# One transformer block on one core: the relative-position bias is expanded by a store and a load on GpSimd's queue instead of by an overlapping load on SP's

## The chip, the core and the metric

The kernel runs on one core of a Trainium2 chip. The core has five engines that run side by side: TensorE (PE, matrix products), VectorE (DVE), ScalarE (ACT), GpSimd (POOL) and SyncE (SP, which here only issues transfers). They share an on-chip memory, SBUF, of 128 rows (partitions); TensorE writes its results to PSUM. Transfers (DMAs) between device memory and SBUF are issued by SP, ACT or GpSimd and carried out by 16 DMA engines. Engines wait for each other by semaphores that the program sets and waits on. The metric is the time of one execution on the device, in microseconds (us).

## What is computed

One block over 512 tokens of width 1024: a norm, a mixer of three branches (attention in chunks, spatial gating, a gated recurrence), a projection, and a mixture of 16 experts. The change touches the attention bias, and the order of a few steps of the first norm. The part of the reference that matters:

```python
def chunked_rel_attention(q, k, v, rel_bias):
    ...
    scores = jnp.einsum('bcqhd,bckhd->bhcqk', q, k_band).astype(jnp.float32) * (A_HEAD_DIM ** -0.5)
    q_pos = A_LEFT_CHUNKS * CHUNK + jnp.arange(CHUNK)
    k_pos = jnp.arange(A_BAND)
    rel = jnp.clip(q_pos[:, None] - k_pos[None, :], -REL_CLIP, REL_CLIP) + REL_CLIP
    bias = rel_bias.astype(jnp.float32)[:, rel]
    ...
    scores = jnp.where(valid[None, None, :, None, :], scores + bias[None, :, None], -1e30)
    probs = jax.nn.softmax(scores, axis=-1).astype(v.dtype)
```

`rel_bias` has 8 heads with 257 values each. A query at position p and a key at position k get the value with index p − k + 128, held between 0 and 256. For a tile of 128 queries and the 256 keys next to it, each query row therefore reads the same list of values, shifted by one from row to row.

## The kernel before

**Weights.** TensorE works in float32 by three products (`three`): each weight block of 128 x 1024 values is loaded to one of four buffers `raw` (`load`, line 371), ScalarE copies it to `w_hi` (`split_hi`, line 330), and GpSimd subtracts to get `w_lo` (`split_lo`, line 342). TensorE waits for `w_lo` of a block (`lo_wait`) before its 24 matmuls (lines 946 to 948). Blocks are numbered: 0 to 3 hold the gating columns, 4 to 7 the values of the attention, 8 and up the rest, in a fixed order. The load of block b waits for the split of block b − 4; the ScalarE part of block b waits until TensorE has used block b − 4.

**The start.** SP issues the loads of x (four tiles of 128 tokens), of blocks 0 to 3 and of small tensors, then, as the splits free buffers, of blocks 4 to 7. ScalarE sums the squares of the tiles of x; DVE and GpSimd (`pow`, line 528) make the factor; DVE normalises each tile (line 1278); TensorE turns it (line 957); ScalarE writes `xn_hi` (line 651); DVE subtracts to `xn_lo` (`x_lo`, line 1268). TensorE starts tile t of block 0 when `xn_lo` of tile t is there. GpSimd splits blocks 0 to 2, sets a buffer to zero (line 533, for later zero stores by SP, which waits for `zero_done` ahead of block 8), and goes on with the splits of blocks 3 to 10.

**The bias.** ScalarE's queue loads the table (8 rows of 257 values) to the first 8 rows of `probs`. DVE repeats the last value up to 384 columns (line 1257). ScalarE's queue stores these 8 x 384 values, 12 KB, to `toep` in device memory (line 645). SP's queue loads `bias`, 128 rows x 8 heads x 256 columns, from it, row p starting one element later than row p − 1 (line 409). The columns of a row then run backwards in the key, so `bias_and_max` on DVE reads them with a step of −1 (line 1344). Where the distance is beyond the table, one column serves as a constant (line 1342). GpSimd writes −1e30 into a corner of `bias` (line 539), for keys of a later chunk, after the split of block 8. The first use of `bias` is the attention of the first pair of heads, from 98 us.

The numbers of lines are those of the profile of this kernel; the changed kernel has its own.

Of the kernel before, what the change touches and what calls it, by code (L numbers as in the profile page):

```python
# [22 lines left out]
F32 = mybir.dt.float32  # L23
# [3 lines left out]
ALU = mybir.AluOpType  # L27
# [3 lines left out]
P = 128  # L31
TOK = 512
NT = TOK // P
# [3 lines left out]
HEADS = 8  # L37
DH = AW // HEADS
CHUNK = 64
NPAIR = AW // P  # L40
CLIP = 128
# [7 lines left out]
NEG = -1e30  # L49
# [7 lines left out]
AHEAD = 3  # L57
# [4 lines left out]
B_PAIR = 8  # L62
# [32 lines left out]
def build(nc, a, out):  # L95

    slots = nc.dram_tensor("slots", [SLOT_TILES * P, D], F32, kind="Internal").ap()
    toep = nc.dram_tensor("toep", [HEADS, 3 * P], F32, kind="Internal").ap()

    w_in = a["w_in"][0]  # L100
    w_branch = a["w_branch"][0]
# [4 lines left out]
    with ctx:  # L106
        def sem(name):
            return ctx.enter_context(nc.semaphore(name))
# [4 lines left out]
        def sb(stack, name, shape, dt=F32):  # L113
            return stack.enter_context(nc.sbuf_tensor(name, shape, dt))
# [32 lines left out]
        with ExitStack() as s1:  # L147

            v_rows = sb(s1, "v_rows", [P, NT, AW])
            bias = sb(s1, "bias", [P, HEADS, 2 * P])  # L150
            qT = sb(s1, "qT", [P, 2, TOK])
            kT = sb(s1, "kT", [P, 2, TOK])
            probs = sb(s1, "probs", [P, 2, TOK])
# [70 lines left out]
        def y_hi(t):  # L224
# [6 lines left out]
        S = {n: sem(n) for n in (  # L231
            "x0_sq_done x0_stat x0_rstd x0_norm x0_turned xn_hi_done xn_done "
            "hi_act lo_pool lo_dve w_used taken "
            "ident_done consts_pool consts_dve zero_done zeros_stored "
            "g1_in chan_in diag_in sgu_in relb_in toep_filled toep_out bias_in bias_done route_in g2_in "
            "sgu_raw sguT_ps sguT_done mask_done sv_sq sv_stat sv_rstd sv_done sp_exp sp_done halved "
            "conv_done gates_ps gates_done "
            "decay_done mult_in mult_done u_done c_mid b_mid ch bh c_ready b_ready mix_ps "
            "scores_ps biased exped normed probsT_ps probsT_done out_ps a_hi a_ready "
# [112 lines left out]
        def pair_block(j, r):  # L352
            return B_PAIR + PER_PAIR * j + r
# [8 lines left out]
        def _(sp):  # L362
# [42 lines left out]
                                  a[w][0].rearrange("(c h) i j -> h i c j", h=2)[h]).then_inc(S["diag_in"], 16)  # L405
            for kp in range(4):
                load(B_V + kp, rows2(w_in, 2 * kp, V0), 2)
            sp.wait_ge(S["toep_out"], 16)
            sp.dma_start(bias[:, :, :], bass.AP(toep.tensor, 1, [[1, P], [3 * P, HEADS], [1, 2 * P]]))\
              .then_inc(S["bias_in"], 16)  # L410

            def cols(c0):
                return w_in[:, c0:c0 + P].rearrange("(k p) n -> p k n", p=P)
# [103 lines left out]
        def _(pool):  # L517
# [12 lines left out]
            for b in range(AHEAD):  # L530
                split_lo(pool, b)

            pool.memset(gate_buf[:, 0:2, :], 0.0).then_inc(S["zero_done"], 1)
            for b in range(AHEAD, B_PAIR + AHEAD):
                split_lo(pool, b)
                if b == B_PAIR:

                    pool.wait_ge(S["bias_in"], 16)
                    pool.memset(bias[0:CHUNK, :, 0:CHUNK], NEG).then_inc(S["bias_done"], 1)

                    pool.wait_ge(S["sguT_done"], 1)
                    pool.affine_select(out=sgu_wT[:, :, :], in_=sgu_wT[:, :, :], compare_op=ALU.is_ge, fill=0.0,
                                       base=0, pattern=[[0, 4], [1, P]], channel_multiplier=-1)\
                        .then_inc(S["mask_done"], 1)
# [87 lines left out]
        def _(act):  # L632

            act.dma_start(g1_rows[:, :], a["norm1_g"][0:1, :].broadcast_to([P, D])).then_inc(S["g1_in"], 16)
            act.dma_start(probs[0:HEADS, 0, 0:2 * CLIP + 1], a["rel_bias"][0]).then_inc(S["relb_in"], 16)

            for t in range(NT):
                act.wait_ge(x0_in[t], 16)
                if t > 0:
                    act.wait_ge(S["x0_sq_done"], t)  # L640
                act.activation(x0_sq[:, :], x0[:, t, :], ACT.Square, accum_out=stat[:, 0, t:t + 1])\
                   .then_inc(S["x0_sq_done"], 1)

            act.wait_ge(S["toep_filled"], 1)
            act.dma_start(toep, probs[0:HEADS, 0, 0:3 * P]).then_inc(S["toep_out"], 16)

            for t in range(NT):
                if t < AHEAD:
# [11 lines left out]
            for b in range(B_V, B_PAIR):  # L660
                split_hi(b + AHEAD)
                t = b - B_V
# [52 lines left out]
            for j in range(NPAIR):  # L715
                for r in range(PER_PAIR):
                    b = pair_block(j, r)
# [20 lines left out]
                    if r == UU:  # L738
# [5 lines left out]
                        if j > 0:  # L744
# [4 lines left out]
                                       bias=par[:, PAR_BA + j:PAR_BA + j + 1])\  # L749
                           .then_inc(S["gates_done"], 1)  # L750
                        act.activation(igate[:, :], ps[:, 3, :], ACT.Tanh, scale=0.5,
                                       bias=par[:, PAR_BX + j:PAR_BX + j + 1])\
# [4 lines left out]
                                       bias=chan[:, 3, j:j + 1])\  # L757
# [3 lines left out]
                                       bias=chan[:, 2, j:j + 1])\  # L761
# [30 lines left out]
            for m in range(NPAIR):  # L792
                n = 0
                for r in range(PER_OUT):
                    b = out_block(m, r)
# [447 lines left out]
        def _(dve):  # L1243
            chained = [0]

            def link(ins):
# [6 lines left out]
            dve.sem_inc(S["y_dve"], 1)  # L1253
            dve.memset(wa_diag[:, :, :], 0.0).then_inc(S["consts_dve"], 1)
            dve.memset(wx_diag[:, :, :], 0.0).then_inc(S["consts_dve"], 1)
            dve.wait_ge(S["relb_in"], 16)
            dve.tensor_copy(probs[0:HEADS, 0, 2 * CLIP + 1:3 * P],
                            probs[0:HEADS, 0, 2 * CLIP:2 * CLIP + 1].to_broadcast([HEADS, P - 1]))\
               .then_inc(S["toep_filled"], 1)
            dve.wait_ge(S["g1_in"], 16)  # L1260
            def x_mean(t):
                dve.wait_ge(S["x0_sq_done"], t + 1)
# [3 lines left out]
            def x_lo(t):  # L1266
                dve.wait_ge(S["xn_hi_done"], t + 1)
                dve.tensor_tensor(xn_lo[:, :, t * P:(t + 1) * P], turned_x(t),
                                  xn_hi[:, :, t * P:(t + 1) * P].bitcast(F32), ALU.subtract)\
                   .then_inc(S["xn_done"], 1)  # L1270
# [3 lines left out]
            for t in range(NT):  # L1274
                if t + 1 < NT:
# [2 lines left out]
                dve.scalar_tensor_tensor(out=x0[:, t, :], in0=x0[:, t, :], scalar=stat[:, 1, t:t + 1],  # L1278
                                         in1=g1_rows[:, :], op0=ALU.mult, op1=ALU.mult)\
                   .then_inc(S["x0_norm"], 1)  # L1280
            for t in range(NT):
                x_lo(t)

            dve.wait_ge(S["sguT_ps"], 1)
            link(dve.tensor_copy(par[:, :], ps[:, 6, 0:N_PAR]))

# [38 lines left out]
            for t in range(NT):  # L1325
                dve.wait_ge(S["sv_rstd"], t + 1)
                dve.scalar_tensor_tensor(out=sv_rows[:, t, :], in0=sv_rows[:, t, :],
                                         scalar=stat[:, 3, t:t + 1], in1=sgu_g_sb[:, :],
                                         op0=ALU.mult, op1=ALU.mult).then_inc(S["sv_done"], 1)

            def bias_and_max(n):

                h, i = n // NT, n % NT
                w, buf, dst = P * (i + 1), n % 2, probs_of(n)
                dve.wait_ge(S["scores_ps"], n + 1)
                if n == 0:
                    dve.wait_ge(S["bias_done"], 1)
                if n >= 3:
                    dve.wait_ge(S["probsT_ps"], n - 2)
                near = min(2, i + 1) * P  # L1340
                if w > near:
                    link(dve.tensor_scalar(dst[:, 0:w - near], ps[:, 4 + buf, 0:w - near], DH ** -0.5,
                                           bias[:, h, 2 * P - 1:2 * P], ALU.mult, ALU.add))
                link(dve.scalar_tensor_tensor(out=dst[:, w - near:w], in0=ps[:, 4 + buf, w - near:w],
                                              scalar=DH ** -0.5, in1=bias[:, h, near - 1::-1],
                                              op0=ALU.mult, op1=ALU.add))
                dve.tensor_reduce(att[:, n % 3, 0:1], dst[:, 0:w], AX.X, ALU.max, negate=True)\
                   .then_inc(S["biased"], 1)
# [154 lines left out]
            for t in range(NT):  # L1503
                if t < NT - 1:
                    dve.wait_ge(S["x2_ps"], t + 1)
                else:
# [8 lines left out]
                                         in1=g2_rows[:, :], op0=ALU.mult, op1=ALU.mult)\  # L1515
# [190 lines left out]
            for t in range(NT):  # L1706
                dve.wait_ge(got_in[0][t], 16)
                dve.scalar_tensor_tensor(out=y_lo(t), in0=y_lo(t), scalar=w_first[:, 0, t:t + 1],
                                         in1=x_rows[:, t, :], op0=ALU.mult, op1=ALU.add)\
# [14 lines left out]
            for t in range(NT):  # L1724
# [3 lines left out]
                                         in1=y_lo(t), op0=ALU.mult, op1=ALU.add).then_inc(S["y_sum"], 1)  # L1728
# [29 lines left out]
```

## Time and profile before

| | us |
|---|---|
| median of 3 runs | 918.71 |
| lowest and highest run | 917.71 and 920.23 |
| the profiled execution | 917.71 |
| its span in the trace | 915.6 |
| TensorE busy | 818.5 |
| DVE, ScalarE, GpSimd busy | 518.7, 443.8, 396.9 |

The span is the time from the first to the last instruction in the trace; 2.1 us of the execution lie around it. An engine's busy time says how long it executed instructions, not how long others waited for it. Times in the rows below count from the start of the span. In a timeline, neighbouring instructions of one kind are merged; "x3" says how many there are, and a bracket gives the idle time of the engine ahead of the row and what ended it. A name with q (SPq, ACTq) is the engine's queue issuing a transfer.

### The profile page before, as it was taken

The numbers are of one execution on the slowest core, as the hardware profiler recorded it, in microseconds if no ns is written. First come the engines' busy times: TensorE is split into PE (matmuls) and PEld (weight loads), VectorE is DVE, ScalarE is ACT, GpSimd is POOL, SyncE is SP. The second block draws the span as 40 slices with busy tenths as digits, with TensorE's granted clock in tenths as the row PEclk, the third lists the DMA queues.
The fourth block names the chain that finished last, engine by engine and source line by source line (L and its number), as shares of the span: only waits on it lengthen the run. The fifth ranks groups of instructions, "written<-read, shape, count | busy, mean of one in ns | idle before, by whom it ended". The sixth has DMA issues, their size and how long they took to land.

```text
span 915.6 us, 10675 instructions
## 1 busy us (share of the span) xinstructions
PE 818.5 (89%) x3635; PEld 626.2 (68%) x3635; DVE 518.7 (57%) x602; ACT 443.8 (48%) x580; POOL 396.9 (43%) x189
## 2 busy tenths in 40 slices
PE   4999999999989999999999578998889889898960
PEld 4787666666657888888888477766666666666740
DVE  5613748485742203012123456888888888888765
ACT  5345536363632322223222327776666767675732
POOL 6554313232323444444433354655555555554643
PEclk9999999999999999999999879999999999999985
DMA  9566252521112353333365659999999999937835
GB/s 301 160 231 226 72 184 69 185 68 48 47 47 69 92 183 93 98 98 99 95 219 176 229 192 382 392 380 328 339 340 351 335 336 345 346 130 254 296 122 199
DMA packets 126632, 186.76 MB, mean 204 GB/s; under 512 B 9148, under 2 KB 61956, under 8 KB 126596
## 3 DMA queue, kind: packets, MB, share of 16 engines
q1 hardware_dynamic: 119156, 167.82, 53.9%
q10 hardware_dynamic: 5136, 10.08, 2.9%
q0 software_dynamic: 2304, 8.39, 2.5%
q8 instruction: 22, 0.36, 0.2%
q14 instruction: 14, 0.11, 0.0%
HBM read 158.99 MB, written 27.28 MB: 203 GB/s over the span
## 4 chain that ended last, share of the span: by engine, by line
PE 55%; issue 19%; POOL 16%; DVE 5%; ACT 2%; DMA 2%; POOLq 0%; DVEq 0%; ACTq 0%; SPq 0%
PE ps L946 16%; POOL w_lo L348 15%; PE ps L948 15%; PE ps L947 15%; PE ps L1029 2%; PE ps L1009 2%; PE ps L1018 1%; PE ps L1193 1%; DVE rgate L1395 1%; PE ps L1118 1%; DMA x<-in_x 1%; DMA raw_mg<-slots,slot_idx 1%; DMA slots<-y_tile 1%; DVE x L1278 1%; DVE conv L1401 0%
## 5 line engine op out<-in xcount | busy, mean ns | idle before, releaser
L342 POOL TENSOR_TENSOR w_lo<-raw,w_hi 128x1024 fp32r<-128x1024 f32 x73 | 179.0, 2455 | 295.0 <-ACT w_hi L330 295.0
L330 ACT ACTIVATE w_hi<-raw 128x1024 fp32r<-128x1024 f32 x73 | 77.0, 1058 | 175.9 <-PE ps L948 166.3
L946 PE MATMUL ps<-xn_hi,w_hi 128*128 128x512 f32 x352 | 145.4, 413 | 0.0
L946 PE MATMUL ps<-w_hi,xT_hi 128*128 128x512 f32 x256 | 110.3, 431 | 35.3 <-DVE w_lo L348 26.0
L947 PE MATMUL ps<-xn_lo,w_hi 128*128 128x512 f32 x352 | 139.0, 395 | 0.0
L948 PE MATMUL ps<-xn_hi,w_lo 128*128 128x512 f32 x352 | 139.0, 395 | 0.0
L348 POOL TENSOR_TENSOR w_lo<-raw_mg,w_hi 128x1024 fp32r<-128x1024 f32 x29 | 86.7, 2990 | 70.5 <-ACT w_hi L337 70.5
L948 PE MATMUL ps<-w_hi,xT_lo 128*128 128x512 f32 x256 | 102.9, 402 | 0.0
L947 PE MATMUL ps<-w_lo,xT_hi 128*128 128x512 f32 x256 | 102.8, 401 | 0.0
L946 PEld LDWEIGHTS ps<-w_hi,xT_hi 128*128 128x128 f32 x256 | 49.1, 192 | 66.3 <-DVE w_lo L348 37.1
L946 PEld LDWEIGHTS ps<-xn_hi,w_hi 128*128 128x128 f32 x352 | 66.0, 188 | 28.5 <-issue 13.8
L948 PEld LDWEIGHTS ps<-xn_hi,w_lo 128*128 128x128 f32 x352 | 66.0, 187 | 16.1
L947 PEld LDWEIGHTS ps<-xn_lo,w_hi 128*128 128x128 f32 x352 | 66.1, 188 | 14.7 <-issue 1.0
L348 DVE TENSOR_TENSOR w_lo<-raw,w_hi 128x1024 fp32r<-128x1024 f32 x36 | 60.2, 1688 | 19.8 <-ACT w_hi L337 19.8
L1458 DVE SCALAR_TENSOR_TENSOR macc<-raw,ps 128x512 f32<-128x512 f32 x16 | 11.0, 687 | 100.0 <-PE ps L948 99.8
L337 ACT ACTIVATE w_hi<-raw_mg 128x1024 fp32r<-128x1024 f32 x57 | 59.7, 1058 | 12.9 <-PE ps L948 12.8
L337 ACT ACTIVATE w_hi<-raw 128x1024 fp32r<-128x1024 f32 x43 | 44.0, 1055 | 36.0 <-DVE xn L1688 23.7
L946 PE MATMUL ps<-w_hi,hT_hi 128*128 128x512 f32 x128 | 52.8, 412 | 5.6 <-DVE hT_lo L1652 5.6
L948 PEld LDWEIGHTS ps<-w_hi,xT_lo 128*128 128x128 f32 x256 | 49.1, 192 | 12.0
L348 DVE TENSOR_TENSOR w_lo<-raw_mg,w_hi 128x1024 fp32r<-128x1024 f32 x28 | 53.6, 1953 | 5.8 <-ACT w_hi L337 5.5
L348 DVE TENSOR_TENSOR w_lo<-raw_c,w_hi 128x1024 fp32r<-128x1024 f32 x25 | 42.9, 1744 | 22.3 <-ACT w_hi L337 22.3
L947 PEld LDWEIGHTS ps<-w_lo,xT_hi 128*128 128x128 f32 x256 | 49.5, 193 | 8.7
(267 smaller groups left out, 1579.3 us busy)
## 6 DMA issues: line engine op xcount, KB each, us to landing
raw<-in_w_in SPq DMA_DIRECT2D x52, 512.0 KB, 3.8
raw_mg<-in_exp_w_down SPq DMA_DIRECT2D x36, 512.0 KB, 7.4
raw<-in_exp_w_gate SPq DMA_DIRECT2D x28, 512.0 KB, 7.4
raw_a<-in_exp_w_gate SPq DMA_DIRECT2D x27, 512.0 KB, 7.6
raw_c<-in_exp_w_up SPq DMA_DIRECT2D x27, 512.0 KB, 6.3
slots<-raw SPq DMA_DIRECT2D x24, 512.0 KB, 6.5
raw_mg<-in_exp_w_up SPq DMA_DIRECT2D x21, 512.0 KB, 5.5
raw<-in_exp_w_up SPq DMA_DIRECT2D x16, 512.0 KB, 6.0
```

Source lines behind the costliest of these rows:

```text
L330: nc.scalar.activation(w_hi[:, b % HI_SLOTS, :], raw_buf(b), ACT.Copy)\
L337: nc.scalar.activation(w_hi[:, (8 + r) % HI_SLOTS, :], buf, ACT.Copy).then_inc(S["hi_act"], 1)
L342: eng.tensor_tensor(w_lo[:, b % HI_SLOTS, :], raw_buf(b), w_hi[:, b % HI_SLOTS, :].bitcast(F32), ALU.subtract)\
L348: eng.tensor_tensor(w_lo[:, (8 + r) % HI_SLOTS, :], place(at, r)[0], w_hi[:, (8 + r) % HI_SLOTS, :].bitcast(F32), ALU.subtract)\
L946: pe.matmul(dst, hi_l, hi_r, start=start, stop=False)
L947: pe.matmul(dst, hi_l, lo_r, start=False, stop=False)
L948: return pe.matmul(dst, lo_l, hi_r, start=False, stop=stop)
L1009: pe.matmul(ps[:, 4 + n % 2, 0:(i + 1) * P], qT[hp, jp % 2, i * P:(i + 1) * P], kT[hp, jp % 2, 0:(i + 1) * P], start=True, stop=True).then ...
L1018: mm = pe.transpose(ps[:, 6, kt * P:(kt + 1) * P], probs_of(n)[:, kt * P:(kt + 1) * P], ident[:, :])
L1029: mm = pe.matmul(ps[DH * h:DH * (h + 1), 7, i * P:(i + 1) * P], v_rows[:, kt, (2 * jp + h) * DH:(2 * jp + h + 1) * DH], probsT[:, kt * P:( ...
L1118: mm = pe.matmul(ps[:, 0, t * 32:t * 32 + NG + NE], xn2T[:, t % 2, k * P:(k + 1) * P], router_w[:, k, :], start=(k == 0), stop=(k == KD - 1))
L1458: dve.scalar_tensor_tensor(out=macc[:, 1, :], in0=gate_buf[:, g % 3, :], scalar=1.0, in1=ps[:, 2 + c, :], op0=ALU.add, op1=ALU.mult)\
```

## The change

- The table is loaded to a second place in `probs`. DVE now writes a reversed list of 384 values into the first 8 rows of `probs`: 127 times the last value, then the 257 values backwards. These two copies come after all of `x_lo`, where the one old copy came ahead of the norm.
- `toep` becomes 8 x 128 x 384 values. One transfer on GpSimd's queue stores each head's list 128 times, 1.5 MB. GpSimd waits for it to land, and then issues the load of `bias`, in which row p reads its own copy, shifted by one element from row to row. SP and ScalarE's queue no longer take part.
- These two issues and the wait stand on GpSimd ahead of the memset of line 533 and of the split of block 3.
- The corner of −1e30 moves to the other end of the columns, and is written after the split of block 4.
- `bias_and_max` reads `bias` forwards.
- DVE does `x_lo(0)` and `x_lo(1)` after the normalisation of tiles 2 and 3, not after all four.

```diff
-    toep = nc.dram_tensor("toep", [HEADS, 3 * P], F32, kind="Internal").ap()
+    toep = nc.dram_tensor("toep", [HEADS, P, 3 * P], F32, kind="Internal").ap()
...
                 load(B_V + kp, rows2(w_in, 2 * kp, V0), 2)
-            sp.wait_ge(S["toep_out"], 16)
-            sp.dma_start(bias[:, :, :], bass.AP(toep.tensor, 1, [[1, P], [3 * P, HEADS], [1, 2 * P]]))\
-              .then_inc(S["bias_in"], 16)
...
             for b in range(AHEAD):
                 split_lo(pool, b)
 
+
+            pool.wait_ge(S["toep_rev"], 2)
+            pool.dma_start(toep, probs[0:HEADS, 0, 0:3 * P].unsqueeze(1).to_broadcast([HEADS, P, 3 * P])).then_inc(S["toep_out"], 16)
+            pool.wait_ge(S["toep_out"], 16)
+            pool.dma_start(bias[:, :, :], bass.AP(toep.tensor, P - 1, [[3 * P - 1, P], [3 * P * P, HEADS], [1, 2 * P]]))\
+                .then_inc(S["bias_in"], 16)
+
             pool.memset(gate_buf[:, 0:2, :], 0.0).then_inc(S["zero_done"], 1)
             for b in range(AHEAD, B_PAIR + AHEAD):
                 split_lo(pool, b)
-                if b == B_PAIR:
+                if b == AHEAD + 1:
 
                     pool.wait_ge(S["bias_in"], 16)
-                    pool.memset(bias[0:CHUNK, :, 0:CHUNK], NEG).then_inc(S["bias_done"], 1)
+                    pool.memset(bias[0:CHUNK, :, 3 * CHUNK:4 * CHUNK], NEG).then_inc(S["bias_done"], 1)
...
-            act.dma_start(probs[0:HEADS, 0, 0:2 * CLIP + 1], a["rel_bias"][0]).then_inc(S["relb_in"], 16)
+            act.dma_start(probs[0:HEADS, 1, 0:2 * CLIP + 1], a["rel_bias"][0]).then_inc(S["relb_in"], 16)
...
-            act.wait_ge(S["toep_filled"], 1)
-            act.dma_start(toep, probs[0:HEADS, 0, 0:3 * P]).then_inc(S["toep_out"], 16)
...
-            dve.wait_ge(S["relb_in"], 16)
-            dve.tensor_copy(probs[0:HEADS, 0, 2 * CLIP + 1:3 * P],
-                            probs[0:HEADS, 0, 2 * CLIP:2 * CLIP + 1].to_broadcast([HEADS, P - 1]))\
-               .then_inc(S["toep_filled"], 1)
...
                    .then_inc(S["x0_norm"], 1)
-            for t in range(NT):
+                if t >= 2:
+                    x_lo(t - 2)
+            for t in range(NT - 2, NT):
                 x_lo(t)
 
+            dve.wait_ge(S["relb_in"], 16)
+            dve.tensor_copy(probs[0:HEADS, 0, 0:P - 1],
+                            probs[0:HEADS, 1, 2 * CLIP:2 * CLIP + 1].to_broadcast([HEADS, P - 1]))\
+               .then_inc(S["toep_rev"], 1)
+            dve.tensor_copy(probs[0:HEADS, 0, P - 1:3 * P], probs[0:HEADS, 1, 2 * CLIP::-1])\
+               .then_inc(S["toep_rev"], 1)
...
-                                           bias[:, h, 2 * P - 1:2 * P], ALU.mult, ALU.add))
+                                           bias[:, h, 0:1], ALU.mult, ALU.add))
...
-                                              scalar=DH ** -0.5, in1=bias[:, h, near - 1::-1],
+                                              scalar=DH ** -0.5, in1=bias[:, h, 2 * P - near:],
```

On GpSimd, from the first three splits (line 342) to the powers for the gating norm, before:

```order
L342 TENSOR_TENSOR w_lo<-raw,w_hi 128x1024 [waits hi_act] x3
L533 MEMSET raw 128x1024
L342 TENSOR_TENSOR w_lo<-raw,w_hi 128x1024 [waits hi_act] x6
L539 MEMSET bias 64x8x64 [waits bias_in]
L542 AFFINE_SELECT sgu_wT<-sgu_wT 128x512 [waits sguT_done]
L342 TENSOR_TENSOR w_lo<-raw,w_hi 128x1024 [waits hi_act] x2
```

And in the changed kernel, in the same place:

```order
L342 TENSOR_TENSOR w_lo<-raw,w_hi 128x1024 [waits hi_act] x3
L532 DMA toep<-probs 1024x1x384 [waits toep_rev]
L534 DMA bias<-toep 128x8x256 [waits toep_out]
L537 MEMSET raw 128x1024
L342 TENSOR_TENSOR w_lo<-raw,w_hi 128x1024 [waits hi_act] x2
L543 MEMSET bias 64x8x64 [waits bias_in]
L546 AFFINE_SELECT sgu_wT<-sgu_wT 128x512 [waits sguT_done]
L342 TENSOR_TENSOR w_lo<-raw,w_hi 128x1024 [waits hi_act] x6
```

Two transfers, with a wait for DVE and a wait for the first transfer, now stand ahead of the memset and the split of block 3; the write of the corner and the mask of the gating weights have moved from behind block 8 to behind block 4.

On DVE, from the sums of the first norm to the copy of the transposed small tensors (`par`), before:

```order
L1257 COPY probs<-probs 8x127 [waits relb_in]
L1263 TENSOR_SCALAR stat<-stat 128x1 [waits x0_sq_done,g1_in]
L1263 TENSOR_SCALAR stat<-stat 128x1 [waits x0_sq_done]
L1278 SCALAR_TENSOR_TENSOR x<-x,stat,g_rows 128x1024 [waits x0_rstd]
...
L1278 SCALAR_TENSOR_TENSOR x<-x,stat,g_rows 128x1024 [waits x0_rstd] x2
L1268 TENSOR_TENSOR xn_lo<-ps,xn_hi 128x8x128 [waits xn_hi_done] x4
L1285 COPY par<-ps 128x56 [waits sguT_ps]
```

And in the changed kernel, from the third normalisation on:

```order
L1275 SCALAR_TENSOR_TENSOR x<-x,stat,g_rows 128x1024 [waits x0_rstd]
L1265 TENSOR_TENSOR xn_lo<-ps,xn_hi 128x8x128 [waits xn_hi_done]
L1275 SCALAR_TENSOR_TENSOR x<-x,stat,g_rows 128x1024 [waits x0_rstd]
L1265 TENSOR_TENSOR xn_lo<-ps,xn_hi 128x8x128 [waits xn_hi_done] x3
L1284 COPY probs<-probs 8x127 [waits relb_in]
L1287 COPY probs<-probs 8x257
L1290 COPY par<-ps 128x56 [waits sguT_ps]
```

One of the four subtractions has moved ahead of the last normalisation, and the copies of the bias table, two now, from ahead of the norm to behind the last subtraction.

## Rows read from the trace of the kernel before

**Rows 1.** The page, busy time, share of the span and instructions by engine.

```profile
PE 818.5 (89%) x3635; PEld 626.2 (68%) x3635; DVE 518.7 (57%) x602; ACT 443.8 (48%) x580; POOL 396.9 (43%) x189
```

**Rows 2.** Table of stretches: length, busy us by engine, clock, DMA share, GB/s.

```profile
18.35:100.00 81.65, 81.65 (x351) 64.45 (x351) 35.24 (x60) 36.04 (x50) 41.07 (x23) 1.00 0.59 194
...
300.00:510.00 210.00, 210.00 (x930) 170.55 (x928) 47.72 (x56) 57.80 (x71) 85.42 (x45) 1.00 0.39 125
```

**Rows 3.** Timeline of TensorE (start, us, instruction): last transposes, block 0, block 3.

```profile
17.12 1.09 PE L957 MATMUL ps<-ident,x 128*128 128x128 f32 x8 [1.36 <-DVE x L1278]
18.35 0.48 PE L946 MATMUL ps<-w_hi,xn_hi 128*128 128x512 f32 x1
...
36.00 0.40 PE L946 MATMUL ps<-w_hi,xn_hi 128*128 128x512 f32 x1
36.23 0.40 PE L947 MATMUL ps<-w_lo,xn_hi 128*128 128x512 f32 x1
```

**Rows 4.** Timeline of GpSimd, 13 to 52 us.

```profile
13.64 8.06 POOL L342 TENSOR_TENSOR w_lo<-raw,w_hi 128x1024 fp32r<-128x1024 f32 x3
21.62 0.96 POOL L533 MEMSET raw<- 128x1024 f32 x1
27.49 7.12 POOL L342 TENSOR_TENSOR w_lo<-raw,w_hi 128x1024 fp32r<-128x1024 f32 x3 [4.90 <-ACT w_hi L330]
...
50.93 0.52 POOL L539 MEMSET bias<- 64x512 f32 x1
51.41 0.64 POOL L542 TENSOR_SCALAR_AFFINE_SELECT sgu_wT<-sgu_wT 128x512 f32<-128x512 f32 x1
```

**Rows 5.** Timelines of ScalarE and of SP's queue, 16 to 52 us.

```profile
26.37 1.99 ACT L330 ACTIVATE w_hi<-raw 128x1024 fp32r<-128x1024 f32 x2
...
16.01 14.27 SPq L371 DMA_DIRECT2D raw<-in_w_in  x4
30.33 0.47 SPq L409 DMA_DIRECT2D bias<-toep  x1
32.35 19.04 SPq L371 DMA_DIRECT2D raw<-in_w_in  x5
```

**Rows 6.** Timeline of DVE, 6 to 35 us.

```profile
6.27 0.21 DVE L1257 COPY probs<-probs 8x127 f32<-8x127 f32 x1 [4.09 <-DMA probs<-in_rel_bias]
...
11.98 1.27 DVE L1278 SCALAR_TENSOR_TENSOR x<-x,stat,g_rows 128x1024 f32<-128x1024 f32 x1
13.70 3.37 DVE L1278 SCALAR_TENSOR_TENSOR x<-x,stat,g_rows 128x1024 f32<-128x1024 f32 x1 [0.44 <-POOL stat L528]
16.99 4.60 DVE L1268 TENSOR_TENSOR xn_lo<-ps,xn_hi 128x1024 fp32r<-128x1024 f32 x4
...
27.51 2.40 DVE L1304 TENSOR_TENSOR chan<-chan 128x4 f32<-128x4 f32 x1
...
34.87 0.16 DVE L1304 TENSOR_TENSOR chan<-chan 128x4 f32<-128x4 f32 x1
```

**Rows 7.** Groups of DVE instructions by shape, 0 to 330 us: busy us, mean ns.

```profile
L1344 DVE SCALAR_TENSOR_TENSOR probs<-ps,bias 128x256 f32<-128x256 f32 x16 | 6.8, 424 | 3.7 <-PE ps L1009 3.4
...
L1458 DVE SCALAR_TENSOR_TENSOR macc<-raw,ps 128x512 f32<-128x512 f32 x4 | 2.7, 686 | 15.4 <-PE ps L948 15.3
```

**Rows 8.** DMA: GB/s in 40 slices of 0 to 130 us; issues, us to landing.

```profile
GB/s 66 372 414 396 384 265 217 161 5 115 322 320 146 65 161 0 274 421 409 308 51 38 134 151 61 361 420 376 167 72 91 71 36 126 0 55 364 413 300 3
...
raw<-in_w_in SPq DMA_DIRECT2D x11, 512.0 KB, 5.6
...
bias<-toep SPq DMA_DIRECT2D x1, 1024.0 KB, 6.5
...
out<-raw_mg SPq DMA_DIRECT2D x4, 512.0 KB, 2.6
```

**Rows 9.** Timeline of GpSimd at 533 us: two of eight indirect transfers, 128 rows each.

```profile
533.74 1.21 POOL L585 DMA_INDIRECT slots<-xn,slot_idx  x1 [10.41 <-DVE slot_idx L1615]
535.25 0.96 POOL L585 DMA_INDIRECT slots<-xn,slot_idx  x1 [0.30 <-issue]
```

**Rows 10.** Timeline of TensorE after a pause, 882 to 887 us; one table row.

```profile
882.43 0.79 PE L946 MATMUL ps<-w_hi,hT_hi 128*128 128x512 f32 x1 [5.65 <-DVE hT_lo L1652]
...
886.42 0.40 PE L946 MATMUL ps<-w_hi,hT_hi 128*128 128x512 f32 x1
886.66 0.39 PE L947 MATMUL ps<-w_lo,hT_hi 128*128 128x512 f32 x1
883.00:884.00 1.00, 1.00 (x4) 0.79 (x3) 0.78 (x1) 0.00 (x0) 0.60 (x1) 0.50 0.00 0
```

More of the change, by code:

```diff
@@ L234, in build @@
             "ident_done consts_pool consts_dve zero_done zeros_stored "
-            "g1_in chan_in diag_in sgu_in relb_in toep_filled toep_out bias_in bias_done route_in g2_in "
+            "g1_in chan_in diag_in sgu_in relb_in toep_rev toep_out bias_in bias_done route_in g2_in "
             "sgu_raw sguT_ps sguT_done mask_done sv_sq sv_stat sv_rstd sv_done sp_exp sp_done halved "
```

## Prediction, made before the changed kernel was run

> **What bounds the kernel now.** I read the engine totals first: TensorE is busy for 818.5 of 915.6 us [rows 1]. The table of stretches then says where that holds. From 18.35 us, when the first weight block is multiplied, to 100 us, and again from 300 to 510 us, TensorE has no idle time at all [rows 2]. In these stretches a step on another engine costs nothing while it is ready before TensorE asks for it, and costs its full lateness once it is not. So the question about this change, all of which happens before 100 us, is which step is late at TensorE, and by how much. The TensorE timeline gives the deadlines: the transposes of x end at 18.21 us, block 0 starts at 18.35, and block 3 starts at 36.00, each block being 24 matmuls [rows 3].
>
> The GpSimd timeline shows what prepares the blocks [rows 4]. The splits of blocks 0 to 2 run from 13.64 to 21.6 us in one piece, the memset of the zero area takes 0.96 us at 21.62, and the splits of blocks 3 to 5 run from 27.49 in 7.12 us, so about 2.4 us each. Block 3 is therefore ready at about 29.9 us, 6.1 us ahead of TensorE. ScalarE makes the high part of block 3 at 26.37 us [rows 5] and is not touched by the change at this point.
>
> **The change part by part.** *DVE, early x_lo.* x_lo(0) now stands ahead of the last normalisation (line 1278). That normalisation started at 13.70 us and took 3.37 us, while the one before it took 1.27 [rows 6]. It took that long because it waited for GpSimd's first split, which had started at 13.64: a later DVE operation of 4 columns takes 2.40 us beside a split and 0.16 us when GpSimd is idle [rows 6]. The four x_lo took 4.60 us beside the same splits, 1.15 each, so they read PSUM without such a wait. x_lo(0), whose input is ready at 13.64 us, thus fits into time in which the normalisation was blocked anyway, and the normalisation still ends at 17.07. TensorE could start block 0 at 18.21 instead of 18.35 us: worth at most 0.14 us, and nothing if TensorE has to wait at block 3 for another engine, as I expect.
>
> *DVE, the two copies.* The old copy cost 0.21 us at 6.27 us [rows 6], in time in which DVE waited for ScalarE. The new ones come after x_lo(3), at about 20.5 us. They read and write SBUF, so I let them wait for the end of the third split, 21.6 us. The first costs 0.21 again. The second moves 257 columns backwards, for which I take the 0.42 us of a 256-column operation [rows 7]. Both are done at 22.2 us; without the wait it would be 21.6.
>
> *ScalarE and SP, what goes.* The issue of the 12 KB store on ScalarE's queue and that of the bias load on SP's (0.47 us at 30.33 us [rows 5]) go. SP then had its next load at 32.35 only, for which it waited on a split, so the bias load delayed nothing. Gain: zero.
>
> *GpSimd, what comes.* This is the term that counts. Between the split of block 2 and the memset, GpSimd now issues a store and waits until it has landed, then issues the bias load. Behind it on GpSimd stand the memset and the split of block 3, for which TensorE waits. The store is 1024 pieces of 384 floats, 1,572,864 bytes, all read from eight SBUF rows (probs, heads 0 to 7), each row 128 times. No row of the trace shows a large transfer from so few rows, so I bound it. The fullest slice of the DMA row moved 421 GB/s [rows 8], 26.3 GB/s for one of 16 engines. At all 16 the store takes 3.7 us. In a load of 128 rows each engine has eight of them; if eight rows give no more than one such share, it takes 59.8 us. With one engine to each of the eight source rows it would be 7.5 us, with two shares 29.9 us. I take 29.9 us: what is scarce is the source, 196,608 bytes out of every single row, where a 512 KB load asks each row for 4,096, and that puts the store nearer to the slow end.
>
> The Trainium skill ("SBUF — State Buffer", Door 1: The DMA port swizzle) has rows 0 to 3 on one port and 4 to 7 on another, at about 27.2 GB/s each. By that page the data would take an estimated 28.9 us; no transfer of this trace shows it.
>
> Around the data: an issue of a DMA on GpSimd costs 1.21 us the first time and 0.96 after that, for 128 rows [rows 9]. The end costs 1.3 us: a 512 KB store lands 2.6 us after its issue [rows 8], of which 1.3 us are data at the rate above. So the store starts at 22.2, its data at 23.4, and it has landed at 22.2 + 1.2 + 29.9 + 1.3 = 54.6 us. The issue of the bias load has 1024 pieces instead of 128: between 0.96 us (no more than before) and 7.6 us (in proportion). I take 2.7, the geometric mean. Then the memset, 0.96, and the split of block 3, 2.4: 54.6 + 2.7 + 1.0 + 2.4 = 60.7 us. TensorE, asking for it at 36.00, gets it at 60.8: **24.8 us** of standing still.
>
> *The clock.* At 876.8 us TensorE stopped for 5.65 us, and the nine matmuls from 882.43 to 886.42 us came 0.44 us apart, at the lower of the two clock levels, against 0.233 us in block 3 [rows 3, 10]. Nine at the low level cost 3.99 us instead of 2.10: **1.9 us** to add.
>
> *What is late next.* SP's load of block 7 waits for the split of block 3, and block 8 for the memset too, so both are issued after 60 us, where they stood at about 30 and 32 us [rows 5]. A weight load lands 5.6 us after its issue in this part of the run [rows 8], at 66.3 us, and ScalarE turns to block 7 only when block 3 is finished: 60.8 + 5.6 + 1.9 = 68.3. Covered by 2 us. GpSimd waits for the bias load after splitting block 4, at 63.1 us; issued at 57.3 at the latest, with 6.5 us to landing [rows 8], it comes at 63.8. Then 0.5 (memset), 0.6 (mask) and 2.4 us (split) give block 5 at 67.3 [rows 4], while TensorE needs it at 60.8 + 1.9 + 11.2 = 73.9. Covered by 6 us. So it is one stall, and since TensorE is full until 510 us nearly nothing gives it back.
>
> *The attention part.* The bias is read forwards instead of backwards. The backward read of 256 columns takes 424 ns, a forward operation with the same kinds of operands takes 686 for 512 columns [rows 7]: 1.02 ns for each column more, and 256 columns at that slope from 424 fit one line. Backwards costs nothing, so forwards saves nothing. Were it half as long it would still be DVE time beside TensorE's.
>
> *Sum*: the profiled execution took 917.7 us, and 24.8 + 1.9 make it 944.4. The median of the runs lies 1.0 us above that execution: **945.4 us**. About 0.3% (2.8 us) is what a measurement of this kernel can tell from no change.
>
> **The rivals.** *Spread over all engines, not slower.* The store goes at 3.7 us. Then block 3 is split at 60.7 − 26.2 = 34.5 us, before TensorE asks, and the time is 918.6, the early x_lo included. This decides below 5.1 us of data. For it: 1024 pieces are enough for every engine, and the destination is contiguous. Against: the eight source rows. *Eight engines*: 7.5 us, a stall of 2.4 us and up to 1.9 for the clock: 923.0. The Trainium skill ("DMA: Bandwidth & Descriptors", Why a DMA increments its semaphore by 16 and not by 1) lets both patterns' slowest dimensions, here 8 and 1024, set the number of engines: eight. That rule alone gives this rival; the trace does not show which limit comes first. *Four shares*: 15.0 us, 930.5. *One share*: 59.8 us, 975.3. *Slow issue*: 1024 pieces cost 7.6 us in both issues, the first wholly ahead of its data; 6.4 + 4.9 more, 956.7. *Faster*: block 0 a little earlier and the queues free, with the store out of the way. No row gives more than 0.14 us.
>
> **How the numbers follow.** Chances: forecast with two shares 0.66 (its own bounds, issue of the bias load 0.96 or 7.6 us, copies done at 21.6 us: 943 to 950), slow issue 0.09, four shares 0.05, eight engines 0.07, all engines 0.05, one share 0.06, faster 0.02. Forecast, slow issue and four shares hold 0.80, so the range is 930 to 957. Slower by over 0.3% holds 0.66 + 0.09 + 0.05 + 0.07 + 0.06 = 0.93, the same 0.05, faster 0.02.
>
> **What would show it.** In the profile after: the memset of the zero area on GpSimd, at 21.6 us before, at about 57 us; one TensorE wait of about 25 us for w_lo before block 3; 0.44 us between matmuls for about 4 us after it, and no other new wait before 100 us; slices with DMA at about 50 GB/s between 25 and 53 us; the 256-column bias operation still at 424 ns. I am wrong if the store lands before 31 us or after 60, if the GpSimd issues take several us each, or if the loads of blocks 7 and 8, now late, make a second stall.

## The result, and the profile after

| | before | changed |
|---|---|---|
| median, us | 918.30 | 945.56 |
| lowest and highest run | 917.71 and 920.23 | 944.41 and 946.62 |
| span of the profiled execution | 915.6 | 943.7 |
| TensorE busy | 818.5 | 822.7 |

The ratio of the changed kernel's runs to those of the kernel before is 1.030, with a 95% interval of 1.0281 to 1.0318. The change costs 27.3 us.

The page's line of engine totals answers to [rows 1]. TensorE is busy for 4.2 us more, although it has the same 3635 matmuls: a sign that some of them ran at the low clock.

```profile
PE 822.7 (87%) x3635; PEld 629.2 (67%) x3635; DVE 510.1 (54%) x603; ACT 443.8 (47%) x580; POOL 399.9 (42%) x191
```

The place is found fastest with TensorE's waits from 15 us to the end, three lines of the view for the changed kernel and two for the one before (what waited, what for: us in total, times, longest):

```profile
PE ps L947 <- POOL w_lo L342: 27.6, 2, 24.6
PE ps L947 <- DVE w_lo L348: 26.0, 24, 1.8
...
PE ps L1160 <- DVE picked_bf L1583: 9.6, 1, 9.6
```

```profile
PE ps L946 <- DVE w_lo L348: 26.0, 24, 1.8
...
PE ps L946 <- POOL w_lo L342: 3.0, 1, 3.0
```

The wait for GpSimd's w_lo went from 3.0 us, once, to 27.6 us, twice; the expert stage's 26.0 us in 24 waits are the same. So there is one new wait, of 24.6 us. GpSimd's timeline, which answers to [rows 4], shows what GpSimd did in that time:

```profile
13.64 8.02 POOL L342 TENSOR_TENSOR w_lo<-raw,w_hi 128x1024 fp32r<-128x1024 f32 x3
22.27 1.34 POOL L532 DMA_DIRECT2D toep<-probs  x1 [0.60 <-DVE probs L1287]
57.66 0.98 POOL L534 DMA_DIRECT2D bias<-toep  x1 [34.06 <-DMA toep<-probs]
58.64 0.97 POOL L537 MEMSET raw<- 128x1024 f32 x1
59.55 4.67 POOL L342 TENSOR_TENSOR w_lo<-raw,w_hi 128x1024 fp32r<-128x1024 f32 x2
```

The store is issued at 22.27 us, GpSimd stands still for 34.06 us until it has landed, and then come the issue of the load, the memset and the split of block 3. In TensorE's timeline, which answers to [rows 3] and [rows 10], block 3 starts at 61.96 instead of 36.00 us, and its first nine matmuls are 0.43 us apart (a row with x1 is one matmul; the first number is its start):

```profile
17.14 1.28 PE L958 MATMUL ps<-ident,x 128*128 128x128 f32 x8 [1.93 <-DVE x L1275]
18.08 0.78 PE L947 MATMUL ps<-w_hi,xn_hi 128*128 128x512 f32 x1
...
61.96 0.80 PE L947 MATMUL ps<-w_hi,xn_hi 128*128 128x512 f32 x1 [24.59 <-POOL w_lo L342]
62.55 0.63 PE L948 MATMUL ps<-w_lo,xn_hi 128*128 128x512 f32 x1
...
65.86 0.39 PE L947 MATMUL ps<-w_hi,xn_hi 128*128 128x512 f32 x1
```

From 61.96 to 65.86 us nine matmuls took 3.90 us, at a granted clock of 0.52 of full speed, where nine matmuls of block 3 took 2.10 before: 1.8 us for the clock. 25.96 us later and 1.8 us slower make 27.8 of the 28.1 us by which the span grew.

What the store itself does is seen in the table of stretches, here 10 us in the middle of it (length, busy us of PE, PEld, DVE, ACT and POOL, clock, DMA share, GB/s), and in the issues by line (KB, us to landing), which answer to [rows 8]:

```profile
40.00:50.00 10.00, 0.00 (x0) 0.00 (x0) 0.00 (x0) 0.00 (x0) 0.00 (x0) 0.59 0.48 49
```

```profile
toep<-probs POOLq DMA_DIRECT2D x1, 1536.0 KB, 35.1
bias<-toep POOLq DMA_DIRECT2D x1, 1024.0 KB, 6.1
```

No engine of the core computes, the DMA engines show a busy share of 0.48, and only 49 GB/s move. The two last numbers belong together. 0.48 of 16 is 7.7 engines, which are busy with 6.4 GB/s each, where a busy engine moved 26.3 in [rows 8]. Eight engines are held, and something else limits them.

On DVE, x_lo(0) runs from 13.65 us ahead of the last normalisation, as forecast, and that one still ends where it did, at 17.1 us; the first copy takes 1.08 us, as it waits for the end of the third split (21.66 us), and the second 0.27. The forward read of the bias takes what the backward read took in [rows 7]:

```profile
13.65 1.23 DVE L1265 TENSOR_TENSOR xn_lo<-ps,xn_hi 128x1024 fp32r<-128x1024 f32 x1 [0.39 <-ACT xn_hi L652]
14.79 2.30 DVE L1275 SCALAR_TENSOR_TENSOR x<-x,stat,g_rows 128x1024 f32<-128x1024 f32 x1
...
20.66 1.08 DVE L1284 COPY probs<-probs 8x127 f32<-8x127 f32 x1
21.67 0.27 DVE L1287 COPY probs<-probs 8x257 f32<-8x257 f32 x1
```

```profile
L1349 DVE SCALAR_TENSOR_TENSOR probs<-ps,bias 128x256 f32<-128x256 f32 x16 | 6.8, 423 | 3.7 <-PE ps L1010 3.4
```

### The profile page after: what moved, and what is told of

Its sections match the earlier page's. It is cut to its first block, busy times and chain, and to the rows that moved or that the text cites. A ratio compares the mean times of both kernels' runs of the same rounds, so it can differ in the third digit from the quotient of the medians.

```text
span 943.7 us, 10676 instructions
## 1 busy us (share of the span) xinstructions
PE 822.7 (87%) x3635; PEld 629.2 (67%) x3635; DVE 510.1 (54%) x603; ACT 443.8 (47%) x580; POOL 399.9 (42%) x191
## 4 chain that ended last, share of the span: by engine, by line
PE 52%; issue 18%; POOL 16%; DMA 6%; DVE 6%; ACT 2%; POOLq 0%; SPq 0%; DVEq 0%; ACTq 0%
PE ps L947 15%; POOL w_lo L348 15%; PE ps L948 14%; PE ps L949 14%; DMA toep<-probs 4%; PE ps L1030 2%; PE ps L1010 2%; PE ps L1019 1%; PE ps L1194 1%; DMA raw<-in_w_in 1%; DVE rgate L1400 1%; PE ps L1119 1%; DMA raw_mg<-slots,slot_idx 1%; POOL w_lo L342 0%; DVE conv L1406 0%
```

## The experiments

Two things had to be shown: that the whole loss hangs on GpSimd's place in the order, and why the store takes 35 us. The second had been an assumption in the prediction, bounded but not seen. Each group of runs has its own runs of the kernel before beside it.

### 1. GpSimd waits later

The store stays where it is. The wait for it and the load of the bias move behind GpSimd's split of block 10, the wait for the load and the corner of the bias behind the split of block 12.

```diff
             pool.dma_start(toep, probs[0:HEADS, 0, 0:3 * P].unsqueeze(1)...).then_inc(S["toep_out"], 16)
-            pool.wait_ge(S["toep_out"], 16)
-            pool.dma_start(bias[:, :, :], bass.AP(toep.tensor, ...)).then_inc(S["bias_in"], 16)
...
+            pool.wait_ge(S["toep_out"], 16)
+            pool.dma_start(bias[:, :, :], bass.AP(toep.tensor, ...)).then_inc(S["bias_in"], 16)
...
+            pool.wait_ge(S["bias_in"], 16)
+            pool.memset(bias[0:CHUNK, :, 3 * CHUNK:4 * CHUNK], NEG).then_inc(S["bias_done"], 1)
```

> The changed kernel with the store issued where it is, but with GpSimd's wait for it and the issue of the bias load moved behind the split of block 10, and the write of the corner behind the split of block 12. Theory (all of the loss is GpSimd standing between the splits of blocks 2 and 3, plus the clock): the store still takes about 35 us to land and runs beside the splits; TensorE does not wait at block 3; 918.3 us, give or take 1.5. Rival (something else in the change costs too: the slow store holds back weight loads, or the load of the bias is slow from its new place in device memory): the TensorE wait goes but 922 us or more stay, with new waits before 100 us.

Measured: 921.11 us (12 runs) beside 919.32 (35 runs), ratio 1.0028, interval 1.0014 to 1.0042. About 25 of the 27 us are gone, with the store as slow as before: it landed 33.9 us after its issue. But 2.6 us stayed by the ratio (1.8 by the medians). That is more than the 918.3 give or take 1.5 of the theory and less than the 922 of the rival, and the rival had named the kind of thing to look for. TensorE's waits from 15 to 100 us have one for w_lo, 1.3 us before block 7, and ScalarE's timeline says where that came from:

```profile
PE ps L958 <- DVE x L1275: 1.4, 1, 1.4
PE ps L947 <- POOL w_lo L342: 1.3, 1, 1.3
```

```profile
35.87 1.06 ACT L330 ACTIVATE w_hi<-raw 128x1024 fp32r<-128x1024 f32 x1 [4.54 <-PE ps L949]
55.88 1.06 ACT L330 ACTIVATE w_hi<-raw 128x1024 fp32r<-128x1024 f32 x1 [18.95 <-DMA raw<-in_w_in]
```

And the weight loads issued from 27 to 70 us, shortest, median and longest time to landing:

```profile
DMA to landing us min/median/max: 3.8/11.4/26.3
```

The weight load of block 7 was issued at 29.5 us, while the store was running, and had landed only at 55.8: 26.3 us, where such a load takes about 4. The next two, also issued while the store ran, took 25.6 and 24.5 us. None of the three landed more than half a microsecond before the store (56.2 us). The store does not only keep GpSimd waiting, it holds up the loads issued behind it.

### 2. The early x_lo alone

```diff
                    .then_inc(S["x0_norm"], 1)
-            for t in range(NT):
+                if t >= 2:
+                    x_lo(t - 2)
+            for t in range(NT - 2, NT):
                 x_lo(t)
```

> The kernel before with only the early x_lo. Theory A (what the prediction said): block 0 starts at 18.2 instead of 18.35 us, worth at most 0.14 us, so no difference. Theory B (from the trace after, in which TensorE paused 1.93 us ahead of the last transposes instead of 1.36 and ran block 0's first eight matmuls at the low clock): the earlier x_lo brings a low clock at 18 us with it, and without the stall behind it that costs 1.2 us: 919.5.

Measured: 918.12 us (12 runs) beside 919.32 (35), ratio 0.9988, interval 0.9976 to 0.9999. Theory B falls: it expected 919.5, slower than before. The profiled execution of this run did have the low clock at block 0, after a pause of 2.37 us:

```profile
17.11 1.97 PE L957 MATMUL ps<-ident,x 128*128 128x128 f32 x8 [2.37 <-DVE x L1278]
18.73 0.78 PE L946 MATMUL ps<-w_hi,xn_hi 128*128 128x512 f32 x1
19.31 0.63 PE L947 MATMUL ps<-w_lo,xn_hi 128*128 128x512 f32 x1
```

The kernels of experiments 1, 7, 8 and 9 have the same early x_lo and ran block 0 at the full clock. So the low clock at 18 us came in some of the profiled executions and not in others. The traces show what TensorE did before it. In the six profiled executions with the low clock at block 0 (the changed kernel and experiments 2 to 6) it had done its first 24 transposes in 4.2 to 4.8 us and then paused for 1.9 to 2.5 us. In the five with the full clock (the kernel before and experiments 1, 7, 8 and 9) they took 5.0 to 5.4 us and the pause 1.4 to 1.7. Why the transposes were faster in some executions than in others stays open. If the early x_lo gains anything, it is of the size of 1 us, less than I said can be told from no change.

### 3. The same pieces from 128 rows

```diff
-            pool.dma_start(toep, probs[0:HEADS, 0, 0:3 * P].unsqueeze(1).to_broadcast([HEADS, P, 3 * P])).then_inc(...)
+            pool.dma_start(toep.rearrange("h p c -> p h c"),
+                           probs[:, 0, 0:3 * P].unsqueeze(1).to_broadcast([P, HEADS, 3 * P])).then_inc(...)
```

> The changed kernel with the store read from all 128 rows of probs, 8 times each, instead of from 8 rows, 128 times each: the same 1024 pieces of 1536 bytes. Rows 8 to 127 hold zeros, so the bias is left out for most queries. Theory (the source rows are the limit): the store lands 6 to 9 us after its issue, block 3 is split by 36 us, and the time is 918 to 921. Rival (the number of pieces, device memory, or GpSimd's own way of issuing is the limit): it still takes 30 us or more, about 945.

Measured: 919.98 us (8 runs) beside 919.32 (35), ratio 1.0002, interval 0.9986 to 1.0018. The store landed in 7.4 us, and TensorE did not wait for w_lo. Pieces, bytes, destination and queue are the same. What differs is the source rows, and with them the order of the pieces and the number of busy DMA engines, as the busy share of 1.00 below shows against 0.48. This run alone does not tell rows from engines; the next one does. In its first 3 us in the open the transfer holds all engines and moves 388 GB/s:

```profile
24.00:27.00 3.00, 3.00 (x16) 2.26 (x15) 0.85 (x3) 0.00 (x0) 0.00 (x0) 1.00 1.00 388
```

This run is also the control for everything else in the change. With the store out of the way, all the other edits together cost nothing that can be measured.

### 4. Eight rows, four apart

```diff
-            act.dma_start(probs[0:HEADS, 1, 0:2 * CLIP + 1], a["rel_bias"][0]).then_inc(S["relb_in"], 16)
+            for h in range(HEADS):
+                act.dma_start(probs[4 * h:4 * h + 4, 1, 0:2 * CLIP + 1],
+                              a["rel_bias"][0][h:h + 1, :].broadcast_to([4, 2 * CLIP + 1])).then_inc(S["relb_in"], 16)
...
-            pool.dma_start(toep, probs[0:HEADS, 0, 0:3 * P]...
+            pool.dma_start(toep, probs[0:4 * HEADS:4, 0, 0:3 * P]...
```

> The changed kernel with the eight heads' lists in rows 0, 4, 8 to 28 instead of 0 to 7 (the table is loaded by eight small transfers, four rows each, and the copies run over 32 rows). Same eight source rows, same bytes, same pieces. The Trainium skill (SBUF - State Buffer, Door 1: The DMA port swizzle) has rows 0 to 3 and 4 to 7 on two ports and these rows on eight. Theory P (neighbouring rows share a path): about four times as fast, landing in 9 to 11 us, time 918 to 923. Theory R (one row gives no more than 6 GB/s, wherever it lies): 35 us again, 945. Theory N (eight rows keep eight engines, whatever the row): 35 us again if an engine reading one row is slow by itself.

Measured: 921.28 us (8 runs) beside 919.32 (35), ratio 1.0024, interval 1.0011 to 1.0037. The store landed in 10.7 us instead of 35.1. The rows of the two views, 5 us inside the transfer and the idle time of GpSimd behind it:

```profile
26.00:31.00 5.00, 5.00 (x23) 4.05 (x23) 3.98 (x21) 2.11 (x3) 0.00 (x0) 1.00 0.53 214
```

```profile
22.17 1.34 POOL L532 DMA_DIRECT2D toep<-probs  x1 [0.60 <-DVE probs L1289]
33.19 0.98 POOL L534 DMA_DIRECT2D bias<-toep  x1 [9.68 <-DMA toep<-probs]
37.53 0.49 PE L949 MATMUL ps<-w_hi,xn_hi 128*128 128x512 f32 x1 [0.25 <-POOL w_lo L342]
```

The busy share is 0.53, still about eight engines, but now they move 214 GB/s, 27 each, as much as the 26.3 of a busy engine in [rows 8]. Theories R and N are out: a single row gives 27 GB/s when no neighbouring row is read with it. In the changed kernel each of the eight rows gave 6 GB/s, a quarter of that. The run is 2.2 us slower than the kernel before by the ratio. The last row accounts for most of it: block 3, ready only when GpSimd has split it, starts at 37.53 us, 1.5 us later than the 36.00 of [rows 3]. TensorE is seen to wait only 0.3 us of that, since in this profiled execution the low clock at block 0 had made it late already. The other 0.7 us I can't assign.

### 5 and 6. Half the length, half the pieces

```diff
# 5: 1024 pieces of 192 floats
-            pool.dma_start(toep, probs[0:HEADS, 0, 0:3 * P].unsqueeze(1).to_broadcast([HEADS, P, 3 * P])).then_inc(...)
+            pool.dma_start(toep, probs[0:HEADS, 0, 0:3 * P // 2].unsqueeze(1).to_broadcast([HEADS, P, 3 * P // 2])).then_inc(...)
# 6: 512 pieces of 384 floats
+            pool.dma_start(toep, probs[0:HEADS, 0, 0:3 * P].unsqueeze(1).to_broadcast([HEADS, P // 2, 3 * P])).then_inc(...)
```

> The changed kernel with the store's 1024 pieces cut to 192 floats each (768 bytes), from rows 0 to 7 as before; the load of the bias reads the smaller tensor at other places, so the bias is wrong. Theory (bytes out of rows 0 to 7 at 48 GB/s): 16.4 us of data, landing 18 to 19 us after the issue, the TensorE wait at block 3 shrinks from 24.6 to about 8 us, 929 us. Rival (a fixed cost for each of the 1024 pieces, 0.27 us on each of eight engines): 35 us to landing, 945.

> The changed kernel with 512 pieces of 384 floats (64 copies of each head's list instead of 128); the load of the bias reads the smaller tensor at other places, so the bias is wrong. Both theories of the run with half the length expect half here: 18 to 19 us to landing, a wait of about 8 us at block 3, 929 us. With the run before it tells bytes from pieces; longer than 20 us would mean a fixed part in the store that neither has.

Measured: half the length landed in 19.0 us, with a wait of 8.7 us at block 3, 931.23 us (2 runs) beside 918.27 (17), ratio 1.0145, interval 1.0128 to 1.0163. Half the pieces landed in 17.4 us, with a wait of 6.9 us, 930.76 us (2 runs), ratio 1.0140, interval 1.0122 to 1.0157. The two waits, half the length first:

```profile
PE ps L947 <- POOL w_lo L342: 8.7, 1, 8.7
PE ps L947 <- POOL w_lo L342: 6.9, 1, 6.9
```

So it is bytes: halving either number about halves the time to landing. The two differ by 1.6 us, of which 0.27 are in GpSimd's issue (1.34 and 1.07 us); with one profiled execution each, this does not show that pieces cost something by themselves. Both confirm the price of the wait: each microsecond by which the store lands earlier is a microsecond less at TensorE. Both runs came out 2 us above the 929 that I expected, with the landing and the waits about as expected.

### 7. The store on ScalarE's queue

```diff
-            pool.wait_ge(S["toep_rev"], 2)
-            pool.dma_start(toep, ...).then_inc(S["toep_out"], 16)
...
+            act.wait_ge(S["toep_rev"], 2)
+            act.dma_start(toep, ...).then_inc(S["toep_out"], 16)
             act.wait_ge(S["sp_exp"], 1)
```

> The changed kernel with the same store from rows 0 to 7 issued on ScalarE's queue instead of GpSimd's; GpSimd still waits for it ahead of the bias load, the memset and the split of block 3. Theory (the source rows limit, whoever issues): landing after 33 to 36 us, TensorE waits 24 to 26 us at block 3, 945 us. Rival (it is GpSimd's way of issuing that is slow): landing in 6 to 12 us, 919 to 923.

Measured: 946.64 us (2 runs) beside 918.27 (17), ratio 1.0313, interval 1.0295 to 1.0331. The wait of GpSimd, from the issue of the load back to the end of its third split, is again 35 us (ScalarE's queue issued the store at 22.0 us, 34.7 us before that load):

```profile
56.67 1.12 POOL L532 DMA_DIRECT2D bias<-toep  x1 [34.97 <-DMA toep<-probs]
```

Who issues the store makes no difference to its length.

### 8. Rows apart, and waiting later

The edits of experiments 1 and 4 together.

> The first experiment (GpSimd waits for the store only after the split of block 10) with the eight lists in rows 0, 4 to 28, so that the store lands in about 11 us. In the first experiment the load of block 7, issued beside the slow store, took 26.3 us to land, and TensorE waited 1.3 us for it at block 7. Theory (that delay is what was left of the loss there): no TensorE wait for w_lo before 100 us, the load of block 7 lands in 4 to 8 us, 918 to 920 and no difference that can be told from before. Rival (something else of the change costs 2 to 3 us): 921 again.

Measured: 918.26 us (12 runs) beside 918.27 (17), ratio 1.0002, interval 0.9990 to 1.0013. The loads of weights from 20 to 70 us landed in 3.6 to 7.7 us, that of block 7, issued while the store ran, in 5.9, and TensorE's only wait from 15 to 100 us is the old one for x:

```profile
PE ps L960 <- DVE x L1277: 1.7, 1, 1.7
```

So what was left in experiment 1 goes when the store is fast. The trace there puts 1.3 us of it on the load of block 7; the rest is not assigned to one wait. With both mended, the change is neutral. It is not a gain over the kernel before.

### 9. Eight rows, sixteen apart

```diff
-            pool.dma_start(toep, probs[0:4 * HEADS:4, 0, 0:3 * P]...
+            pool.dma_start(toep, probs[0:P:16, 0, 0:3 * P]...
```

(against experiment 4; the table is loaded to 16 rows for each head)

> The changed kernel with the eight heads' lists in rows 0, 16, 32 to 112, the widest even spacing. With rows 4 apart the store landed in 10.7 us, with neighbouring rows in 35.1. Theory W (the further apart the rows, the better): 10.7 us or less, 921. Theory P (the Trainium skill, SBUF - State Buffer, Door 1: The DMA port swizzle: rows 0 and 32 share a port, 16 and 48, 64 and 96, 80 and 112, so four ports in all): twice what two ports gave, 96 GB/s, 16.4 us of data, 18 to 19 us to landing as in the run with half the bytes, a wait of 7 to 9 us at block 3, 930.

Measured: 935.05 us (2 runs) beside 919.21 (3), ratio 1.0171, interval 1.0142 to 1.0201. The store landed in 21.2 us, and in the open it ran at 96 GB/s, with the busy share of eight engines (a stretch, the landing, and TensorE's wait):

```profile
32.00:38.00 6.00, 4.38 (x19) 3.19 (x17) 0.23 (x2) 1.06 (x1) 0.00 (x0) 1.00 0.49 96
toep<-probs POOLq DMA_DIRECT2D x1, 1536.0 KB, 21.2
PE ps L949 <- POOL w_lo L342: 12.3, 1, 12.3
```

Theory W falls, since rows further apart are slower than rows four apart. The rate is what theory P gave. Its landing, its wait and its time I had put too low (18 to 19 us, 7 to 9 us and 930; measured 21.2, 12.3 and 935): GpSimd issued the store 0.6 us later in this run, weight loads shared its first microseconds, and block 3 was asked for at 36.4 us instead of 37.4 in the changed kernel, which had the low clock at block 0.

The three placements of eight rows, and all 128 rows, with what moved when the store had the engines to itself:

| rows of the lists | busy share | GB/s | us to landing |
|---|---|---|---|
| 0 to 7 (changed kernel) | 0.48 | 49 | 35.1 |
| 0, 16, ... 112 (9) | 0.49 | 96 | 21.2 |
| 0, 4, ... 28 (4) | 0.53 | 214 | 10.7 |
| all 128 (3) | 1.00 | 388 | 7.4 |

The same eight engines move 49, 96 or 214 GB/s: two and four times about 24, and eight times 27. The Trainium skill ("SBUF — State Buffer", Door 1: The DMA port swizzle) puts groups of rows on ports to SBUF of about 27.2 GB/s each, and these three placements on two, four and eight of them. By that map the traces show 24 to 27 GB/s a port, so they agree. The engine count by the Trainium skill ("DMA: Bandwidth & Descriptors", Why a DMA increments its semaphore by 16 and not by 1) is eight for a pattern of 8 by 1024. The busy shares of 0.48 to 0.53 agree.

## Why the prediction was right, and where it was not

**The bound and the place.** Right. TensorE is full until it asks for block 3, and GpSimd's store ahead of the split of block 3 is the whole loss: experiment 1 takes away nearly all of it by moving the wait alone, experiment 3 by making the store fast. That nearly nothing gives the stall back holds too, but not for the reason alone that TensorE is full until 510 us. [Rows 2] show that for 18 to 100 and 300 to 510 us only. From 100 to 300 us TensorE was idle for 6.6 us. It waits as long there in the changed kernel (3.6 us for `att`, 3.0 for `w_lo`), so none of the stall comes back.

**The store's data, the term that counted.** I took two shares of 26.3 GB/s and 29.9 us, between bounds of 3.7 and 59.8, because the source rows are scarce. The rate came out nearly right, 49 GB/s, but more by luck than by the reason that I gave, the 196,608 bytes out of every single row. Experiment 4 takes as many bytes out of each of eight rows, at 214 GB/s. That a store from these rows is slow holds (experiment 3). That it gets two shares, and not one or four, was a choice between bounds. Issue to landing was to be 32.4 us and took 35.1. At 49 GB/s the data alone are 32.1 us, 2.2 more than I had taken, which is most of the difference. What was not in the prediction's sum is how the limit arises. It had counted rows and shares, but eight rows give 49, 96 or 214 GB/s, by where they lie.

**The issues.** Mis-sized. I gave 2.7 us to the issue of the load with its 1024 pieces, the geometric mean of 0.96 and 7.6. It took 0.98: a direct transfer of 1024 pieces costs GpSimd no more than an indirect one of 128 rows in [rows 9]. The issue of the store took 1.34 (1.2 taken). The rival of the slow issue, 0.09, was wrong altogether.

**The sum.** Block 3 was to start at 60.8 us and started at 61.96. The store's +2.7 us, the issue's −1.7 and some tenths at the semaphores make that up. The wait was to be 24.8 us and is 24.6, which is closer than the steps deserve: in the profiled execution TensorE came to block 3 about 1.2 us late, after a low clock in block 0 that the prediction did not have. Both the length of the store and that of the issue were off, in opposite directions.

**The clock.** Right: 1.9 us taken from the pause at 876.8 us, 1.8 measured.

**What is late next.** Right: the loads of blocks 7 and 8 and the corner of the bias made no second wait; GpSimd did not even wait for the bias load, which landed 6.1 us after its issue. But the reason that these loads were not hurt is that they were issued after the store had landed. I had weighed how late they are issued, and not what the slow store does to a load beside it. That became 26.3 us in experiment 1.

**Early x_lo.** Right in that it does not count here. Where the clock at block 0 is full, it starts at 17.94 to 18.02 us (experiments 1, 7 and 8) against 18.35: 0.3 to 0.4 us, over twice the 0.14 us that I allowed. I had taken the end of the transposes' row, 18.21 us, as the earliest start, but in experiment 1 it starts at 17.94 while that row ends at 18.18. In time, experiment 2 gives 0.1%, with an interval that just excludes zero.

**The attention part.** Right: 423 ns forwards, 424 backwards.

**The rivals.** "All engines, not slower" needs the data in 5.1 us. It is the case of experiment 3, which landed in 7.4 us in all and was neutral. "Eight engines", with 7.5 us of data and 923.0 us, is that of experiment 4: about 7.3 us of data at 214 GB/s, and 921.3 us. In the changed kernel the number of engines is indeed eight, as that rival said, but with the rows where they are another limit comes first.

## What to carry to other kernels

A store that reads few SBUF rows is not priced by its bytes at the full DMA rate: here it went at 49 to 214 GB/s by where its eight rows lay. If a small table must be read many times, put its rows four apart or spread it over all rows first. In this trace, a DMA share near 0.5 with 49 GB/s, an eighth of the 388 of a full one, was the sign of it, and the loads issued behind such a store are suspect too. And a queue that computes for the critical path (here GpSimd's splits) is no place to wait for a transfer: issue it there if need be, and put the wait behind the work that others are waiting for.

## What was not expected of the hardware

- Behind the store from rows 0 to 7, three 512 KB weight loads took 24.5 to 26.3 us to land instead of about 4, though that store moved only 49 GB/s. A load issued just before it (21.7 us) landed in 4.3. Behind the store from rows four apart, the two loads took 5.9 and 4.9 us (experiment 8).
- GpSimd issued a direct transfer of 1024 pieces in 0.94 to 1.12 us, like an indirect one of 128 rows, and the store from eight rows in 1.07 us for 512 pieces and 1.34 for 1024 (1.14 from 128 rows).
- The clock at the first weight block, 18 us into the run, was low in some profiled executions and full in others of kernels with the same order of instructions up to there; it was low where the transposes before it had been fast and the pause after them long.
